# Queries from x3 times the norm's weight, scaled at eviction; key scores inside the ninth query tile; dots between the two rankings

### Which function is being tuned?

```python
def _rmsnorm(x, g):
    xf = x.astype(jnp.float32)
    y = xf * lax.rsqrt(jnp.mean(xf * xf, axis=-1, keepdims=True) + EPS)
    return (y * g.astype(jnp.float32)).astype(x.dtype)

def _peer(xn, w_query, sub_keys, u_tab, v_tab):
...
    qry = jnp.einsum('td,dhk->thk', xt, w_query).astype(jnp.float32)
    half = P_DKEY // 2
    s1 = jnp.einsum('thk,hnk->thn', qry[..., :half], sub_keys[0].astype(jnp.float32))
    s2 = jnp.einsum('thk,hnk->thn', qry[..., half:], sub_keys[1].astype(jnp.float32))
    v1, i1 = lax.top_k(s1, P_TOPK)
    v2, i2 = lax.top_k(s2, P_TOPK)
    cand = (v1[..., :, None] + v2[..., None, :]).reshape(t, P_HEADS, P_TOPK * P_TOPK)
    best, pos = lax.top_k(cand, P_TOPK)
    expert = (jnp.take_along_axis(i1, pos // P_TOPK, axis=-1) * N_KEYS
              + jnp.take_along_axis(i2, pos % P_TOPK, axis=-1))
    gate = jax.nn.softmax(best, axis=-1)
...
        hid = jax.nn.gelu(jnp.einsum('pd,phkd->phk', xb, u_tab[eb]).astype(jnp.float32),
                          approximate=False)
        return jnp.einsum('phk,phkd->pd', (gb * hid).astype(xb.dtype), v_tab[eb])
...
        h = h + mix @ w_out[l]
        hn = _rmsnorm(h, ffn_norm_g[l])
        h = h + _peer(hn, peer_w_query[l], peer_sub_keys[l], peer_u[l], peer_v[l])
    return _rmsnorm(h, final_norm_g)
```

### Which lines change?

- VectorE forms x3w, x3 times the norm's weight, and splits it; the query tiles run on it. The sum of squares is taken by TensorE inside the first query tile, 1/rms also as a column, and ScalarE applies that column as it evicts each query tile.
- The scores of the first four heads move from behind the ninth query tile to behind its tenth unit of 16.
- hn_four (normed x3w, four copies) is made by VectorE ahead of the first ranking; its 16 turns go, in groups of four, behind query tiles 8 to 11, into banks 6 and 7, and ScalarE copies them out there.
- VectorE does dots 0 to 5 between the rankings of round 0 and round 1, and the rest of the dots ahead of the softmax's sum.

```diff
@@ -294,12 +294,14 @@
         near = words(HLO, 1536).rearrange("p (l h t) -> p l h t", l=NEAR + 1, h=HEADS)
 
 
-        upd2, x3, sq3, hn3, eq = (cube(Z0 + n * 512, KT, OWN) for n in range(5))
+        upd2, x3, sq3, eq = (cube(Z0 + n * 512, KT, OWN) for n in range(4))
         mix_parts = own_parts[:, :, 0:2 * OWN]
         hn_four = words(Z0 + 2560, 2048).rearrange("p (k a t) -> p k a t", k=KT, a=4)
+        x3w = cube(MGHI + 1088, KT, OWN)
         hn_rows, y_acc = words(Z0 + 4608, D), words(Z0 + 6656, D)
         x3_rows, final_w = arena[0:OWN, Z0 + 8704:Z0 + 8704 + D], arena[0:OWN, Z0 + 10752:Z0 + 10752 + D]
         sum3, rms3 = words(MGHI + 1600, OWN), words(MGHI + 1632, OWN)
+        rms_col = arena[0:2 * OWN, MGHI + 1664:MGHI + 1665]
         keys = cube(HLO + 2048, 16, N_KEYS)
         e0 = [BLO]
 
@@ -326,6 +328,7 @@
         hid, hid_act, hid_w = ew(32), ew(32), ew(32)
         ysum, yroot = arena[0:OWN, e0[0]:e0[0] + 4], arena[0:OWN, e0[0] + 4:e0[0] + 6]
         STEPS = 2 * TOPK
+        DOTS_BETWEEN = 6
         gather_at = [HI0 + n * CHUNK for n in range(HI)] + [slot_at[SLOT[n]] for n in range(NT - RAW - EXTRA, NT)]
         NG = len(gather_at)
         gathered = [words(at, D) for at in gather_at]
@@ -380,12 +383,13 @@
             sem("do_ready"), sem("do_copied"))
 
         keys_in, final_in = sem("keys_in"), sem("final_in")
-        x3_ready, x3_sq, x3_summed, x3_ss, x3_rms, hn3_ready = (
-            sem("x3_ready"), sem("x3_sq"), sem("x3_summed"), sem("x3_ss"), sem("x3_rms"), sem("hn3_ready"))
+        x3_ready, x3_sq, x3_summed, x3_ss, x3_rms, x3w_split, rms_col_ready = (
+            sem("x3_ready"), sem("x3_sq"), sem("x3_summed"), sem("x3_ss"), sem("x3_rms"), sem("x3w_split"),
+            sem("rms_col_ready"))
         hn_four_ready, hn_turned, hn_rows_ready, x3_turned, x3_rows_ready = (
             sem("hn_four_ready"), sem("hn_turned"), sem("hn_rows_ready"), sem("x3_turned"), sem("x3_rows_ready"))
-        keyscore, keyscore_copied, idx_ready, best_exp, slots_ready = (
-            sem("keyscore"), sem("keyscore_copied"), sem("idx_ready"), sem("best_exp"), sem("slots_ready"))
+        keyscore, keyscore_copied, idx_ready, best_exp = (
+            sem("keyscore"), sem("keyscore_copied"), sem("idx_ready"), sem("best_exp"))
         g_landed = [sem(f"gather{s}_landed") for s in range(NG)]
         g_used, hid_ready, gelu_done, acc_ready, y_ready, y_added = (
             sem("g_used"), sem("hid_ready"), sem("gelu_done"), sem("acc_ready"), sem("y_ready"), sem("y_added"))
@@ -791,8 +795,24 @@
             for j in range(KT):
                 tile("out2", j, mix_parts)
             fold()
-            pe.wait_ge(x3_summed, 1)
-            mm(banks[4][:, 0:OWN], ones[:, :], sum3, start=True, stop=True).then_inc(x3_ss, 1)
+
+            def sums_of_x3():
+
+                pe.wait_ge(x3_summed, 1)
+                mm(banks[4][:, 0:OWN], ones[:, :], sum3, start=True, stop=True)
+                for a in range(2):
+                    ins = mm(banks[4][a * OWN:(a + 1) * OWN, OWN:OWN + 1], sum3, ones[:, 0:1], start=True, stop=True)
+                ins.then_inc(x3_ss, 1)
+
+            def turn_hn3(g):
+
+                pe.wait_ge(hn_four_ready, 1)
+                if g >= 2:
+                    pe.wait_ge(hn_rows_ready, g - 1)
+                for k in range(4 * g, 4 * g + 4):
+                    ins = mm(banks[6 + g % 2][:, k % 4 * P:(k % 4 + 1) * P], hn_four[:, k, :, :].rearrange("p a t -> p (a t)"),
+                             ident[:, :], start=True, stop=True)
+                ins.then_inc(hn_turned, 1)
 
             def key_scores(r):
 
@@ -804,26 +824,26 @@
                                  keys[:, s * HEADS + hd, :], start=True, stop=True)
                 ins.then_inc(keyscore, 1)
 
-            pe.wait_ge(hn3_ready, 1)
+            pe.wait_ge(x3w_split, 1)
+            for j in range(KT // 2):
+                for k in range(KT):
+                    unit(NO["query", j], k, mix_parts)
+                    if j == 0 and k == KT // 2:
+                        sums_of_x3()
             pe.wait_ge(keys_in, 16)
-            for j in range(KT // 2):
-                tile("query", j, mix_parts)
             for j in range(KT // 2, KT):
                 for k in range(KT):
-                    unit(NO["query", j], k, hn3)
+                    unit(NO["query", j], k, x3w)
                     if j == KT // 2 and k == 3:
                         fold()
-                if j == KT // 2:
-                    key_scores(0)
+                    if j == KT // 2 and k == 9:
+                        key_scores(0)
+                if j < KT // 2 + 4:
+                    turn_hn3(j - KT // 2)
             fold()
             key_scores(1)
 
             pe.wait_ge(tile_evac, NT)
-            pe.wait_ge(hn_four_ready, 1)
-            for k in range(KT):
-                ins = turn(banks[k // 4][:, k % 4 * P:(k % 4 + 1) * P], hn_four[:, k, :, :].rearrange("p a t -> p (a t)"))
-            ins.then_inc(hn_turned, 1)
-            pe.wait_ge(hn_rows_ready, 1)
             for k in range(KT):
                 ins = turn(banks[k // 4][0:OWN, k % 4 * P:(k % 4 + 1) * P], x3[:, k, :])
             ins.then_inc(x3_turned, 1)
@@ -1217,25 +1237,27 @@
             act.wait_ge(x3_ready, 1)
             fn(sq3, x3, ACT.Square).then_inc(x3_sq, 1)
             act.wait_ge(x3_ss, 1)
-            fn(rms3, banks[4][:, 0:OWN], ACT.Sqrt, bias=eps_col[:, :], scale=1.0 / D).then_inc(x3_rms, 1)
+            fn(rms3, banks[4][:, 0:OWN], ACT.Sqrt, bias=eps_col[:, :], scale=1.0 / D)
+            fn(rms_col, banks[4][0:2 * OWN, OWN:OWN + 1], ACT.Sqrt, bias=eps_col[0:2 * OWN, :], scale=1.0 / D).then_inc(x3_rms, 1)
 
             def scores(r):
                 act.wait_ge(keyscore, r + 1)
                 fn(esc[:, r, :, :], banks[4 + r][:, 0:2 * P].rearrange("p (s n) -> p s n", s=2),
                    ACT.Copy).then_inc(keyscore_copied, 1)
 
+            act.wait_ge(rms_col_ready, 1)
             for j in range(KT):
-                if j == KT // 2 + 1:
+                slot("query", j)
+                if j == KT // 2:
                     scores(0)
-                slot("query", j)
-                take_rows("query", j, OWN if PLAIN[NO["query", j]] else 2 * OWN)
+                if KT // 2 < j <= KT // 2 + 4:
+                    g = j - KT // 2 - 1
+                    act.wait_ge(hn_turned, g + 1)
+                    fn(hn_rows[:, g * 512:(g + 1) * 512], banks[6 + g % 2][:, :], ACT.Copy).then_inc(hn_rows_ready, 1)
+                m = OWN if PLAIN[NO["query", j]] else 2 * OWN
+                take_rows("query", j, m, scale=rms_col[0:m, :])
             finish(NO["query", KT - 1])
             scores(1)
-            fn(hn_four, hn3.unsqueeze(2).broadcast_to([P, KT, 4, OWN]), ACT.Copy).then_inc(hn_four_ready, 1)
-            act.wait_ge(hn_turned, 1)
-            for b in range(4):
-                ins = fn(hn_rows[:, b * 512:(b + 1) * 512], banks[b][:, :], ACT.Copy)
-            ins.then_inc(hn_rows_ready, 1)
             act.wait_ge(x3_turned, 1)
             for b in range(4):
                 ins = fn(x3_rows[:, b * 512:(b + 1) * 512], banks[b][0:OWN, :], ACT.Copy)
@@ -1745,15 +1767,18 @@
                 taken("out2", 8 * q + 7)
                 ins = v.tensor_tensor(x3[:, part, :], x2own[:, part, :], upd2[:, part, :], ALU.add)
             ins.then_inc(x3_ready, 1)
+            dve.wait_ge(x3_ready, 1)
+            link(v.tensor_tensor(x3w, x3, cols("ffn", KT).unsqueeze(2).broadcast_to([P, KT, OWN]), ALU.mult))
+            keep_split(mix_parts[:, :, 0:OWN], mix_parts[:, :, OWN:2 * OWN], x3w).then_inc(x3w_split, 1)
             dve.wait_ge(x3_sq, 1)
             v.tensor_reduce(sum3, sq3.rearrange("p k t -> p t k"), AX.X, ALU.add).then_inc(x3_summed, 1)
             dve.wait_ge(x3_rms, 1)
+            v.reciprocal(rms_col, rms_col).then_inc(rms_col_ready, 1)
             link(v.reciprocal(rms3, rms3))
-            link(v.tensor_tensor(hn3, x3, b3(rms3, KT), ALU.mult))
-            link(v.tensor_tensor(hn3, hn3, cols("ffn", KT).unsqueeze(2).broadcast_to([P, KT, OWN]), ALU.mult))
-            keep_split(mix_parts[:, :, 0:OWN], mix_parts[:, :, OWN:2 * OWN], hn3).then_inc(hn3_ready, 1)
-            for j in range(KT):
+            for j in range(KT // 2):
                 prepare(NO["query", j])
+            v.tensor_tensor(hn_four, x3w.unsqueeze(2).broadcast_to([P, KT, 4, OWN]),
+                            rms3.unsqueeze(1).unsqueeze(1).broadcast_to([P, KT, 4, OWN]), ALU.mult).then_inc(hn_four_ready, 1)
 
 
             def top16(vals, at, src, spare):
@@ -1767,7 +1792,8 @@
                 carry()
                 return v.max_index(at[:, 8:16], vals[:, 8:16], spare)
 
-            for r in range(2):
+            def rank(r):
+
                 dve.wait_ge(keyscore_copied, r + 1)
                 for s in range(2):
                     ins = top16(ev[:, r, s, :], ei[:, r, s, :], esc[:, r, s, :], esc2[:, r, s, :])
```

(21 more changed lines are left out.)

### What did one profiled run look like?

One profiled execution on the slowest core, in us unless ns is written; L12 is line 12 of the kernel. 1 busy time (PEld: TensorE's weight loads), 2 busy tenths in 40 slices (PEclk: granted clock), 3 DMA queues, 4 the chain that ended last, 5 costly groups with the idle time before them and its releaser, 6 DMA issues.

```text
span 2118.7 us, 35576 instructions; the slowest of 8 cores (2107.9 to 2118.7 us)
## 1 busy us (share of the span) xinstructions
PE 1830.6 (86%) x15804; PEld 1776.1 (84%) x15804; DVE 1333.2 (63%) x1351; ACT 919.1 (43%) x1109; POOL 123.0 (6%) x113
## 2 busy tenths in 40 slices
PE   6999999999999999999999999979999979883001
PEld 5789999999999999999999999978998868772000
DVE  3667878855444455555557675567565576756977
ACT  4543443444333445555554334545656563631000
POOL 3000000000000000000000000000000000014830
PEclk9999999999999999999999999989999988886555
DMA  9965666655545544444444656534345365789997
GB/s 305 308 235 197 221 236 219 219 207 185 185 179 179 179 160 161 169 168 160 166 173 175 223 206 233 187 114 140 140 145 172 113 205 199 236 291 330 343 337 242
DMA packets 60458, 436.65 MB, mean 206 GB/s; under 512 B 6896, under 2 KB 7536, under 8 KB 7664
## 3 DMA queue, kind: packets, MB, share of 16 engines
q1 hardware_dynamic: 50208, 364.53, 49.6%
q0 software_dynamic: 9216, 67.11, 9.3%
q10 hardware_dynamic: 880, 2.71, 0.4%
HBM read 434.07 MB, written 0.26 MB: 205 GB/s over the span
## 4 chain that ended last, share of the span: by engine, by line
PE 75%; DMA 8%; DVE 8%; ACT 4%; POOL 3%; issue 2%; SPq 0%; DVEq 0%; POOLq 0%; ACTq 0%
PE bank L486 21%; PE bank L488 20%; PE bank L487 20%; DMA arena<-in_peer_v,arena 5%; PE bank L483 2%; POOL arena L1913 2%; DVE w_lo L1282 2%; PE bank L493 2%; DMA arena<-in_w_ada 2%; ACT w_hi L858 2%; PE bank L492 1%; PE bank L747 1%; DMA arena<-in_w_query 1%; PE bank L757 1%; DMA arena<-in_w_in 1%
## 5 line engine op out<-in xcount | busy, mean ns | idle before, releaser
L1282 DVE TENSOR_TENSOR w_lo<-arena,w_hi 128x2048 fp32r<-128x2048 f32 x304 | 694.4, 2291 | 473.3 <-ACT w_hi L858 469.8
L486 PE MATMUL bank<-h_hi,w_hi 128*128 128x256 f32 x3008 | 866.4, 288 | 19.7 <-DVE w_lo L1282 9.8
L487 PE MATMUL bank<-h_lo,w_hi 128*128 128x256 f32 x3008 | 855.1, 284 | 0.0
L488 PE MATMUL bank<-h_hi,w_lo 128*128 128x256 f32 x3008 | 855.1, 284 | 0.0
L486 PEld LDWEIGHTS bank<-h_hi,w_hi 128*128 128x128 f32 x3008 | 581.3, 193 | 27.1 <-issue 18.4
L858 ACT ACTIVATE w_hi<-arena 128x2048 fp32r<-128x2048 f32 x304 | 579.7, 1907 | 37.3 <-DMA arena<-in_w_ada 24.4
L487 PEld LDWEIGHTS bank<-h_lo,w_hi 128*128 128x128 f32 x3008 | 581.6, 193 | 0.3
L488 PEld LDWEIGHTS bank<-h_hi,w_lo 128*128 128x128 f32 x3008 | 580.9, 193 | 0.0
L867 ACT ACTIVATE arena<-bank,par 128x256 f32<-128x256 f32 x144 | 68.5, 475 | 396.7 <-PE bank L488 396.5
L834 PE MATMUL bank<-arena,same_token 128*32 128x512 f32 x8 | 5.8, 898 | 175.4 <-DVE arena L1824 175.4
L834 PEld LDWEIGHTS bank<-arena,same_token 128*32 128x32 f32 x8 | 1.2, 159 | 179.6 <-issue 178.3
(11 more groups left out here) (364 smaller groups left out, 2270.2 us busy)
## 6 DMA issues: line engine op xcount, KB each, us to landing
arena<-in_w_in SPq DMA_DIRECT2D x216, 1024.0 KB, 5.2
arena<-in_w_ada SPq DMA_DIRECT2D x48, 1024.0 KB, 8.4
arena<-in_w_out SPq DMA_DIRECT2D x32, 1024.0 KB, 6.6
arena<-in_w_pb SPq DMA_DIRECT2D x16, 1024.0 KB, 5.0
arena<-in_w_pa SPq DMA_DIRECT2D x16, 1024.0 KB, 5.6
arena<-in_w_query SPq DMA_DIRECT2D x16, 1024.0 KB, 17.4
arena<-in_x ACTq DMA_DIRECT2D x1, 2048.0 KB, 17.1
arena<-in_x SPq DMA_DIRECT2D x1, 2048.0 KB, 14.9
```

What stands on the lines that cost most here:

```text
L486: mm(bank[:, 0:T], wh, hi[:, k, :], start=first, stop=False)
L487: mm(bank[:, 0:T], wh, lo[:, k, :], start=False, stop=False)
L488: ins = mm(bank[:, 0:T], wl, hi[:, k, :], start=False, stop=last)
L1282: v.tensor_tensor(w_lo[s][:, :, :], raw[s], w_hi[m % HI][:, :, :].bitcast(F32), ALU.subtract).then_inc(split, 1)
```

### How fast was the old version?

| | before |
|---|---|
| time, median of 3 (lowest, highest) | 2128.35 us (2124.55, 2138.27) |
| the profiled execution's own time | 2120.39 us |
| its span, slowest of 8 cores | 2118.7 us (fastest 2107.9) |
| PE, DVE, ACT, POOL busy | 86%, 63%, 43%, 6% |
| weight rounding on ACT, L858, mean | 1907 ns |
| weight rest on DVE, L1282, mean | 2291 ns |
| software queue (the gathers) | 9216 packets, 67.11 MB |
| GB/s in the last six of 40 slices | 236, 291, 330, 343, 337, 242 |

### What happened to the run time?

Change in run time: -0.34%.

| | before | after |
|---|---|---|
| time, median of 13 executions each, same chip | 2126.31 us | 2119.73 us |
| ratio | | 0.9966, 95% interval 0.9953 to 0.9979 |
| the profiled execution's own time | 2120.39 us | 2120.72 us |
| its span, slowest core (fastest) | 2118.7 us (2107.9) | 2119.0 us (2104.2) |
| x3 complete, mean of the 8 cores in the profile | 1853.4 us | 1857.0 us |

The change makes the kernel faster by 0.34%, or 7.2 us (0.9966 of 2126.31), with 4.5 to 10.0 us as the interval; the two medians in the table differ by 6.6 us. The spans of the two profiled executions don't show it: 2119.0 against 2118.7 us. In the one after, x3 was complete 3.6 us later on the mean of the cores, behind some 1850 us of unchanged code. So I measure from x3 and not from zero.

What follows compares the result with a forecast made beforehand. DMA engines were taken to bound the kernel behind the first gather. An earlier start of 2.5 (norm) + 1.4 + 0.3 us (scores), about 4.5 us with rounding, inside the 8.1 us hole, gave 2123.5 us, range 2114 to 2131.

Steps and rivals of the forecast that it cites:

- A time of 2123.5 us, 4.85 us under the kernel before, within 1%: Whole kernel: 2123.5 us, range 2114 to 2131; chances 0.95 within 1%, 0.03 faster and 0.02 slower by over 1%.
- The engines are the bound behind the first gather, and the gain is the hole ahead of it: Gathers: DMA engines are full behind the first gather; only the 8.1 us unused between 1890 and 1905 us can be won.
- The norm is worth 3.9 us at tile 0, less 1 to 2 us given back, 2.5 us net: From x3 to query tile 0: start some 3.9 us earlier, 1 to 2 us lost as the third tile's rounding waits for 1/rms.
- The scores are worth 1.4 + 0.3 us: Ninth query tile: scores ahead of 12 matmuls win 1.4 us, ScalarE's copy ahead of that tile's rows 0.3 us more.
- The dots between the rankings are worth nothing, as the queue isn't empty (share 1.01 at 1935 to 1940 us): Between the rankings: dots free places earlier but feed a queue that was not empty, so they were given nothing.
- The slower side: Ahead of gather 16: six dots with late gathers delay VectorE's ranking of round 1 until the queue runs dry; about 2132 us.
- The turns behind four plain tiles cost nothing at the end: Last query tiles: turns add about 0.9 us behind each of four plain tiles, where gathers already queue; nothing on the end.

### Why was the prediction right in its range and half wrong in its reason?

The main cause of the measured outcome is that the DMA engines, which set the pace from the first gather to the end, lost two stretches without work. Ahead of the first gather the idle time fell from 7.8 to 3.9 us a core, as the first gather moved from 41.5 to 38.1 us behind x3; ahead of gather 12 it fell from 2.3 to 0.1 us a core. Together that is 6.1 us in the first pair of profiles, and in later executions the mean span of the cores fell by 6.2 us (2113.5 to 2107.3, standard errors 0.3 and 0.4). One number fits less well: from first gather to last gathered row the mean fell by 0.9 us only in the first pair of profiles (204.6 to 203.7), and by 2.2 us in a later profile of the changed kernel (202.5). The kernel's time fell to 0.9966 of before in the first rounds (7.2 us) and to 0.9960 in later ones (8.5 us). With the second part of the change alone (early hn_rows, six dots between the rankings, the others ahead of the softmax's sum) it was 0.9980.

- **A time of 2123.5 us, 4.85 us under the kernel before, within 1%.** Measured: 2119.73 us, inside the range of 2114 to 2131; that is 6.6 us under by the medians and 7.2 us by the ratio. The direction and the mechanism of the first half held; the size was short by the second half.
- **The engines are the bound behind the first gather, and the gain is the hole ahead of it.** Held. x3 to the first gather fell by 3.4 to 3.6 us, and the step from the second part of the change alone (early hn_rows and dots, start as before) to the whole change moved the mean core by 4.0 us and the slowest by 4.1 us: within the noise of some 0.5 us the earlier start was passed on whole. The Trainium skill, "Perfetto Trace Analysis", section "Optimization Strategy", advises to look for the gaps on the engine that should be saturated and for the semaphore that each of them waits on; the trace agrees for both holes (release by the ranking, and 19.6 us for the first dot).
- **The norm is worth 3.9 us at tile 0, less 1 to 2 us given back, 2.5 us net.** Tile 0 did start 3.8 us earlier (5.8 to 2.0 us behind x3). Net it was 2.3 us: with norm and scores as before the first gather stood 41.7 us behind x3, with the scores alone as before 39.4 us. So 1.5 us were given back. Rounding the third tile ahead of the root brought 0.9 us of them back, as the prediction's reason said; where the other 0.6 us goes was not located.
- **The scores are worth 1.4 + 0.3 us.** Measured 1.3 us (39.4 against 38.1 us). The sum of the start's terms was 4.2 us, called 4.5; it measured 3.6 us.
- **The dots between the rankings are worth nothing, as the queue isn't empty (share 1.01 at 1935 to 1940 us).** This is the step that failed. The share was that of core 2, the one on the page, which had the latest first gather of all and 0.3 us of idle time between 32 and 60 us behind its first gather. Core 3, with a span only 0.2 us shorter, had a share of 0.07 in the same 5 us and 5.2 us of idle time, core 1 had 4.6 us, and the mean was 2.3 us. With no dots between the rankings and the rest of the change kept, the hole was there again, 2.0 us in the mean. Twelve places held the engines for 35 to 37 us (release of the thirteenth gather less the idle time, core by core), and the thirteenth gather was released 38.5 us behind the first in the mean, by core 37.0 to 42.0 us: on core 2 that just fits, on others it doesn't. The release hung on the first dot, and that waited for the softmax's sum, which stood ahead of the dots: in the mean the second ranking ended 30.7 us and the first dot began 36.0 us behind the first gather (on core 3 VectorE stood idle for 5.2 us, for ScalarE's exponential behind its copies of x3's rows). By these times, an estimate, the dots ahead of that sum and nothing else would have released the thirteenth gather at about 33 us, inside the 35 to 37 us that the places last, and on core 3 at 36.2 us, where they lasted 36.8. That order is part of the change too and was never run by itself, so the gain is that of the new place of the dots, and how much of it needs six of them between the rankings is open. In the whole change they are needed, as the second scores come 5.2 us later behind the first gather there (26.1 against 20.9 us). The latest releases were on cores 0, 1 and 3, where TensorE's last query tiles, on which the second ranking hung too, had ended late. That second part of the change alone took 2.2 us off the mean core, which is the mean hole within the noise of 0.3 us, and 4.2 us off the slowest. Which core is slowest changes from one execution to the next, and the hole is widest on some of those that can be it; that the removed spread between cores accounts for the difference of 2.0 us fits the spans but was not tested apart.
- **The slower side: six dots hold up the second ranking and the queue runs dry ahead of gather 16.** It didn't come: gather 16 went out 36.6 us behind the first, earlier than the 48.2 us before the change, where it stood in line behind gather 12. The dots held the ranking up by 1.6 us at most (core 2; on core 4 the scores were copied at 1924.7 us and the ranking began at 1926.1 us) and by 0.5 us in the mean.
- **The turns behind four plain tiles cost nothing at the end.** Held at the end of the kernel, though they delay the second scores: with the first gather in its old place those were copied 24.5 us behind it, against 20.9 us before the change. With the turns kept and no dots between the rankings the cores at an undisturbed clock still ended 4.7 us earlier than in the kernel before (mean 2111.6 against 2116.3 us, standard errors 0.7 and 0.6), for a first gather that came 3.4 us earlier.

### What carries over to other kernels?

Where a ring of buffers feeds a saturated queue, compare what the ring holds (places times time per transfer) with the time until the first place is freed; when the two are within a few per cent of each other, some core runs dry although the one on the page doesn't. Read the windows of a suspected hole on every core before a term is set to zero: the slowest core of one execution may be slow for another reason. Then ask what stands in program order between the last thing that the releasing operation needs and that operation: here a sum that nothing in the ring needed cost the first dot 5.3 us. And measure a change in a late stage from an event just ahead of it, as the unchanged part of the program moved by as much (3.6 us) as the first gather did in that stage (3.4 us).

### What did the runs show of the hardware?

- Eight cores with the same instructions differed by 5 us in one short stretch: between the first gather and gather 12 the kernel before took 37.0 us on core 7 and 42.0 us on core 3. Part of it is TensorE standing still among the last query tiles for a reason that the profile doesn't name: 1.5, 2.5, 1.2 and 2.5 us on cores 0 to 3, and nothing on cores 4 to 7. Another part is its clock. On core 3 TensorE was busy for 0.27, 0.35 and 0.14 us of the three microseconds from 1905 to 1908 us; then the granted clock read 0.50, the lower of its two levels (1.2 GHz), from 1909 to 1912 us and 1.00 again from 1913 us. On core 4, which did not stand still, it read 1.00 until its last query tile had ended. Its waits in that stretch (waiter, who for: us in total, times, longest) on core 3 before:

```profile
PE bank L483 <- issue: 2.5, 3, 1.2
```

- In the window of 1935 to 1940 us one core took 421 GB/s (core 2 before) and one 28 GB/s (core 3 before), where 330 to 343 GB/s is what the page shows in the long stretch of gathers. Each core's windows count from its own first instruction, so the two need not be the same moment. Whether a core wins some of what another leaves, which would make a hole cost less than its length, is not shown: the mean span fell by about the holes' whole length, the time from first gather to last row in the first pair of profiles by less.
- A gather's instruction took GpSimd 0.94 us while VectorE stood still or ranked, and 1.9 to 3.0 us beside its dots (1.91 us, one every 2.2 us, in a row of dots). The Trainium skill, "SBUF — State Buffer", section "SBUF: two separate sides", tells that GpSimd, which writes the descriptors of such transfers, is locked out of a port pair that it shares with VectorE while VectorE runs an operation in a 2-port mode, so that the DMA engines sit idle for want of descriptors. The longer instruction would fit such a lock, but no run shows that it is one; the idle engines don't occur here, since a gather needs about 3.1 us of DMA and one was issued every 2.2 us. The share was 0.98 and 0.99 in the windows above in which the dots ran back to back on core 3.
